# Attention on eight cores: VectorE's rope product of the next key or query step goes ahead of a unit's two masks

## What was changed

On DVE alone, the two masks of a unit are no longer issued where the order has S, but held. They are issued behind the rope (the product and both sums) of the next key or query step, or ahead of the next S, PV, preS, prePV or first in the order, whichever comes first. A value step or a small one doesn't release them. The masks' own instructions, and all other engines' programs, stay as they were.

```diff
@@ -837,9 +837,21 @@
                     dve.wait_ge(kout_of(key), KPREV[key]); dve.wait_ge(kcast_ok, KPREV[key])
                 return staged_k(key)
 
-            last_S = None
+            def masks(ck, s):
+                u, prev, own, halo = ck.units[s]
+                n = UNIT[ck.n, s]
+                m = mask[:, 1 if halo else 0, :].unsqueeze(1).broadcast_to([128, 4, 256])
+                for i in range(2):
+                    dve.wait_ge(DONE, ("S", ck.n, s, i))
+                    p = P[:, n % 2, i * 1024:(i + 1) * 1024].rearrange("p (x k) -> p x k", x=4)
+                    v.tensor_tensor(p, p, m, op=ALU.mult).then_inc(*pm_ok.tick(("S", ck.n, s, i)))
+
+            last_S = waiting = None
             for kind, ck, s in attention_order():
                 g, b = ck.g, ck.n % 2
+                if waiting and kind in ("S", "PV", "preS", "prePV", "first"):
+                    masks(*waiting)
+                    waiting = None
                 if kind == "small":
                     key = ("small", g, s)
                     dve.wait_ge(tabb_in, 0)
@@ -870,15 +882,12 @@
                     elif what == "q":
                         lo = (x // 2) * 256
                         rope(key, 256, tb[:, :, 128 + lo:384 + lo], [Qb[:, b, 2 * (x % 2) + a, lo:lo + 256] for a in range(2)])
+                    if waiting and what != "v":
+                        masks(*waiting)
+                        waiting = None
                 elif kind == "S":
-                    u, prev, own, halo = ck.units[s]
-                    n = UNIT[ck.n, s]
                     dve.wait_ge(amask_in, "all")
-                    m = mask[:, 1 if halo else 0, :].unsqueeze(1).broadcast_to([128, 4, 256])
-                    for i in range(2):
-                        dve.wait_ge(DONE, ("S", ck.n, s, i))
-                        p = P[:, n % 2, i * 1024:(i + 1) * 1024].rearrange("p (x k) -> p x k", x=4)
-                        v.tensor_tensor(p, p, m, op=ALU.mult).then_inc(*pm_ok.tick(("S", ck.n, s, i)))
+                    waiting = ck, s
                     last_S = ("S", ck.n, s, 1)
                 elif kind == "preS":
                     m = pmask[:, g, :].unsqueeze(1).broadcast_to([128, 4, 6])
```

## The computation

```
def rope(x, pos):
    ...
    x1, x2 = xf[..., :half], xf[..., half:]
    return jnp.concatenate([x1 * cos - x2 * sin, x2 * cos + x1 * sin], -1).astype(x.dtype)

DIL_GROUPS = ((128, 1), (512, 4), (2048, 16))
for (w, r), q, k, v, off in zip(DIL_GROUPS, qs, ks, vs, offsets):
    n_keys = w // r + 1
    ...
    s = jnp.einsum('bthd,btnhd->bthn', qb, kg) * scale
    s = jnp.where(valid[None, :, None, :], s, -1e30)
    m = jnp.max(s, -1, keepdims=True)
    pe = jnp.exp(s - m)
    den = jnp.sum(pe, -1)
    outs.append(jnp.einsum('bthn,btnhd->bthd', pe, vg) / den[..., None])
```

## Baseline

| | before |
|---|---|
| device time, median of 3 runs (lowest) | 2114.07 us (2112.98) |
| the profiled execution's own time | 2116.39 us |
| its span on the slowest core | 2115.4 us |
| PE busy | 1894.3 us (90%) |
| DVE busy | 1319.2 us (62%) |
| ACT busy | 922.1 us (44%) |
| spans of the eight cores | 2095.3 to 2115.4 us |
| 300 to 380 us (inside attention), PE, DVE, ACT busy | 70.34, 63.64, 27.74 us of 80 |
| 380 to 460 us, PE, DVE, ACT busy | 71.68, 60.90, 26.10 us of 80 |

### Its profile

The page is one execution under the profiler, slowest core; times in us unless marked ns, Lnnn a source line. Parts: engine busy times, 40 slices in busy tenths (PEclk is TensorE's granted clock), DMA queues, the critical chain, the costliest instruction groups (busy, mean ns, idle before and its releaser), DMA issues.

```text
span 2115.4 us, 44284 instructions; the slowest of 8 cores (2095.3 to 2115.4 us)
## 1 busy us (share of the span) xinstructions
PE 1894.3 (90%) x15786; PEld 1051.5 (50%) x16003; DVE 1319.2 (62%) x2294; ACT 922.1 (44%) x1755; POOL 402.6 (19%) x407
## 2 busy tenths in 40 slices
PE   5899898987788988889999999998899999999994
PEld 3566665665344443455555545544444444444442
DVE  3678687787455655566664333359666666567887
ACT  1344333333443444356654322327755556334434
POOL 1000001000544655011111000004200000033332
PEclk9999999999799999999999999999999999999997
DMA  9776824623767979846666364456344122422221
GB/s 162 119 157 137 148 64 76 113 44 55 136 117 162 205 168 194 153 77 130 131 131 112 72 131 96 96 137 220 121 86 83 31 41 35 109 64 75 74 64 62
DMA packets 77865, 231.99 MB, mean 110 GB/s; under 512 B 9042, under 2 KB 38610, under 8 KB 67284
## 3 DMA queue, kind: packets, MB, share of 16 engines
q0 software_dynamic: 41984, 149.80, 41.7%
q1 hardware_dynamic: 35668, 79.35, 11.4%
HBM read 339.21 MB, written 39.70 MB: 179 GB/s over the span
## 4 chain that ended last, share of the span: by engine, by line
PE 61%; DVE 13%; DMA 10%; issue 9%; ACT 5%; POOL 2%; DVEq 0%; ACTq 0%; POOLq 0%; SPq 0%
PE ps L2195 15%; PE ps L1877 10%; PE ps L539 7%; DMA sb_xr<-kb 7%; PE ps L1233 6%; PE ps L546 5%; DVE sb_rtmp L829 3%; PE ps L1323 3%; PE ps L2345 2%; PE ps L1439 2%; PE ps L2025 1%; DMA kvv<-sb_stV 1%; DVE sb_st L2069 1%; DMA sb_xa<-xa 1%; PE ps L1227 1%
## 5 line engine op out<-in xcount | busy, mean ns | idle before, releaser
L2195 PE MATMUL ps<-sb_xT,sb_r 128*128 128x512 bf16 x1250 | 276.3, 379 | 1.6
L539 PE MATMUL ps<-sb_xa,sb_aw 128*128 128x256 bf16 (+1 forms) x1952 | 223.6, 272 | 30.7 <-DMA sb_xa<-xa 23.6
L539 PEld LDWEIGHTS ps<-sb_xa,sb_aw 128*128 128x128 bf16 x1952 | 184.0, 99 | 70.0 <-issue 38.0
L2195 PEld LDWEIGHTS ps<-sb_xT,sb_r 128*128 128x128 bf16 x1280 | 124.2, 98 | 146.5
L829 DVE TENSOR_TENSOR sb_rtmp<-ps,sb_tab 128x1024 f32<-128x1024 f32 (+1 forms) x106 | 124.2, 1171 | 62.0 <-PE ps L539 57.0
L773 ACT ACTIVATE sb_P<-ps 128x1024 bf16<-128x1024 f32 x96 | 92.9, 1019 | 128.8 <-PE ps L557 128.8
L546 PE MATMUL ps<-sb_aw,sb_xa 128*128 128x512 bf16 x498 | 124.0, 390 | 16.5 <-DVE sb_rtmp L829 10.7
L2272 DVE SCALAR_TENSOR_TENSOR sb_cacc<-sb_aext,sb_cw,sb_cacc 128x512 f32<-128x512 f32 x88 | 66.1, 752 | 101.4 <-ACT sb_cacc L2242 101.2
L1877 PE MATMUL ps<-sb_xT,sb_wm 128*128 128x512 bf16 x487 | 117.4, 380 | 4.9 <-issue 3.5
L1233 PE MATMUL ps<-sb_r,sb_xT 128*128 128x512 bf16 x481 | 120.4, 393 | 1.3 <-issue 0.7
L1323 PE MATMUL ps<-sb_khatH,sb_xT 128*128 128x512 bf16 x374 | 97.7, 385 | 9.3 <-DVE sb_khatH L1665 2.4
(11 more groups left out here) (377 smaller groups left out, 3875.7 us busy)
## 6 DMA issues: line engine op xcount, KB each, us to landing
sb_xT<-xg POOLq DMA_DIRECT2D x16, 1024.0 KB, 10.5
sb_xT<-xk POOLq DMA_DIRECT2D x12, 1024.0 KB, 16.6
sb_kvA<-ka POOLq DMA_DIRECT2D x11, 1024.0 KB, 10.0
sb_kvA<-va POOLq DMA_DIRECT2D x11, 1024.0 KB, 15.2
sb_xa<-xa POOLq DMA_DIRECT2D x10, 1024.0 KB, 15.0
sb_xr<-kb POOLq DMA_DIRECT2D x16, 640.0 KB, 17.2
sb_xr<-vb POOLq DMA_DIRECT2D x16, 640.0 KB, 19.9
sb_r<-wu POOLq DMA_DIRECT2D x20, 512.0 KB, 5.2
```

The source lines that it names most:

```text
L539: ins = t_.matmul(ps[:, a * 256:a * 256 + n], w[0][:, k, (2 * qd + a) * 128:(2 * qd + a + 1) * 128], src(k), start=k == 0, stop=k == 7)
L2195: ins = t_.matmul(ps[:, 0:n], WU(f)[:, k, col:col + 128], xcols(k, c)[:, 0:n], start=k == 0, stop=k == 7)
```

## Expected

PE was taken to bound the kernel, DVE close behind. Stops of 74 + 3 + 7 us, less 7 us back at chunk ends and 8 us swallowed by store and load waits, gave +69 us: 2183 us, between 2165 and 2196.

## On the chip

Change in run time: +4.6%.

The changed kernel takes 2206.27 and 2215.70 us, the kernel before 2112.98 to 2115.99 us on the same chip: a ratio of 1.0457, 95% interval 1.0401 to 1.0513, or about +96.6 us between the means.

What follows compares the result with a forecast made beforehand.

Steps and rivals of the forecast that it cites:

- +69 us of net waits: PE's added waits over the whole kernel: 74 + 3 + 7 us lost, less 7 and 8 us.
- a unit's masks were free where they stood: On DVE, masks ran 302.05 to 303.35 while PE was in key and query steps; PV came at 305.04.
- PV would be 1.95 us later in about 38 units (74 us): PE stands still ahead of PV until the second mask ends, about 1.95 us per unit: 38 x 1.95 = 74 us.
- four units with a further step between: Four units with one more step ahead of PV lose about 0.7 us each, 3 us.
- the first chunk's two: Two first-chunk units wait for a query step's rope just ahead of PV, about 3.5 us each, 7 us.
- PE's waits for PSUM banks would become a little shorter: Ahead of value steps: earlier rope products free banks sooner; in the opposing case PE's 10.7 us of waits vanish.
- the strongest case for the other side: PSUM banks free sooner, 10.7 us of PE waits vanish, masks still in time for PV: about 2104 us.
- The 8 us taken off for waits for stores and loads in the first chunks: In the first chunks, waits for stores and loads may swallow 8 us of the loss.

## Looking back

### Why the prediction was right about the stops and wrong about the time

The prediction was 2183 us, the 2114 us of before and +69 us of net waits, between 2165 and 2196, with a chance of 0.94 of slower by over 2%. It became slower, by 4.57% (interval 4.01 to 5.13%), but at 2206 to 2216 us it lies above the range.

The main cause of the measured outcome: attention goes unit by unit (128 queries by 256 keys). In PE's order the product PV of a unit (its masked scores P times the values) stands right behind a key step and a query step (projections whose results DVE rotates by `rope`), and with the change the second mask, which PV needs, ends behind the key step's rope on DVE. PE stands still for 1.97 us in most units, 74.8 us in all in attention, where it had no such wait before. Behind 21 of the 35 stops of 1.97 us or more PE's clock then goes from 2.4 to 1.2 GHz for a while, which made the same matmuls take 32.2 us longer on core 7. With PE kept busy by needless matmuls during the same waits, the kernel took 2189 to 2195 us, and the value steps (projections of 8 matmuls each, often the next long work behind a stop) had their old time; with stops of 1.1 to 1.2 us in most units instead of 1.97, by masks that ran behind the rope's product but ahead of its two sums, it took 2160 to 2166 us, and the clock in attention was on the whole what it had been before the change.

Point by point:

- That a unit's masks were free where they stood, and that PV would be 1.95 us later in about 38 units (74 us): right in the length, which is 1.97 us, and near in the number. The forecast of all new stops was 74 us, and 3 us for four units with a further step between, and 7 us for the first chunk's two: 84 us. The trace has 74.8 us in 39 waits: 33 of 1.97 to 2.32 us (66 us), four of 0.25 to 0.27 us (1 us) and the first chunk's two (3.68 and 3.79 us). That 74 and 74.8 are so close is chance, as they count different things.
- That PE's waits for PSUM banks would become a little shorter: right in kind. The 10.7 us that PE had waited ahead of value steps are gone. That is far less than the stops cost, so the strongest case for the other side (banks free sooner, masks still in time, 2104 us) fell.
- The net of the waits, +69 us: near. PE's idle time in attention rose by 61.8 us on core 7. The 8 us taken off for waits for stores and loads in the first chunks had no row behind them; PE's waits for the loads of x in attention were 23.8 us before and 23.9 us after on core 7.
- Wrong: the sum ended there. It took each stop as 1.95 us of lost time, and all of PE's work behind it at the durations of the rows of before, which were measured at full clock. The missing term is PE's clock: +32.2 us of busy time, about 23 us or more of it on the way to the end. The kernel with PE kept busy had units 8.73 us apart, which is 6.79 us (the old distance) + 1.95 us; with the change they were 10.48 us apart between 345 and 356 us.

The trace of before held a hint. At one chunk change PE stops for 1.91 us and 2.15 us around a value step (the first stop ahead of 323.45), and the next value step takes 1.90 us at full clock. At the next chunk change it stops for 1.90 and 2.15 us, and the next value step takes 2.91 us, with the clock at 0.50 from 364 to 366 us:

```profile
327.28 0.63 PE L557 MATMUL ps<-sb_Qb,sb_Kb 32*128 32x128 bf16 x32 [2.15 <-ACT sb_Kb L730]
327.84 1.90 PE L546 MATMUL ps<-sb_aw,sb_xa 128*128 128x512 bf16 x8
...
358.35 1.67 PE L546 MATMUL ps<-sb_aw,sb_xa 128*128 128x512 bf16 x7 [1.90 <-DVE sb_rtmp L829]
362.17 0.63 PE L557 MATMUL ps<-sb_Qb,sb_Kb 32*128 32x128 bf16 x32 [2.15 <-ACT sb_Kb L730]
362.73 2.91 PE L546 MATMUL ps<-sb_aw,sb_xa 128*128 128x512 bf16 x8
```

So like stops do not always bring the low clock, but a sum over some 40 new stops has to hold a term for it, and the range has to reach as far.

The Trainium skill, on its page "TensorE: Matmul & The Clock Gate", in the section "A second HAM failure mode: psum-queue depth-cycling", describes a kernel whose short pauses between groups of matmuls make the clock swing between its two levels, while the median matmul still shows 379 ns. The traces here agree: the median of the value steps' matmuls is 379 ns before and after, and it is the mean that rose, from 391 to 422 ns on core 7.

### What to carry to other kernels

An instruction may look cheap to delay because its result isn't needed yet; before moving it back, measure its slack to the consumer in the order of the engine that sets the time (here 1.7 us from mask to PV) against what is put ahead of it (a wait for the key step and 2.01 us of rope). Where such a move makes a saturated PE pause once in every period, add to the pauses, as a term that may or may not come, what the matmuls behind them take at half clock, and look at the granted clock of short stretches, since the median of a matmul hides it. If something must be late, give PE other work ahead of the consumer, which took the wait from about 2.0 to 0.23 us in the chunks of dilation 16 here.

### What the runs showed of the hardware that was not expected

- Pauses of 1.97 us once in a unit brought PE's clock to 0.50 in each unit between 345 and 380 us, but pauses of 1.19 us in units 8.05 us apart left it at 1.00 from 360 to 372 us. The two kernels differ by about 55 us, of which some 30 us (74.8 - 44.5) are the pauses themselves.
- The length of the pause alone does not decide it: from 95 to 146 us four pauses of 1.97 to 2.06 us left the clock at 1.00. What does decide it stays open.
- The fall mostly comes behind the pause, not in it. PE was granted 1.00 through the stop that ended at 345.32 us and only then fell: 0.68 in the mean from 346 to 348 us and 0.50 from 348 to 350 us, with PE busy throughout. The one exception is the longest stop, of 3.79 us, which ended at 78.52 us: the mean clock was 0.77 from 76 to 78 us, with no matmul running.
- Needless work kept the clock up too: eight matmuls on the mask tile ahead of each PV, whose result is overwritten, kept the clock at 0.98 in attention (60 to 607 us, against 0.91 with the change from 60 to 626 us).
